# Two transformer blocks on one core: later places for three early transfers, an earlier split of the small weights, and the low parts of the experts' weights on one engine

### What does this kernel compute?

```python
def first_block(x, mem, ...):
    mem_n = rms_norm(mem, mem_norm)
    h = x
    h = h + hybrid_mixer(rms_norm(h, mix_norm[0]), w_in[0], ...)
    h = h + memory_cross_attention(rms_norm(h, cross_norm[0]), mem_n, ...)
    h = h + hierarchical_moe(rms_norm(h, moe_norm[0]), ...)
    return rms_norm(h, final_norm)

def second_block(h, ...):
    for i in range(2):
        h = h + 0.5 * _rmsnorm(_swiglu(_rmsnorm(h, g[0]), ...), g[1])
        h = h + _rmsnorm(attention_i(_rmsnorm(h, g[2])), g[3])
        h = h + 0.5 * _rmsnorm(_swiglu(_rmsnorm(h, g[4]), ...), g[5])
```

### What does the change do?

Three early transfers move. The load of `mem` (1 MB) leaves ScalarE's queue for the main one, behind chunks 4 and 5, and `fox_gain` and `gla_gain` (256 KB each) go behind it, with semaphores of their own. ScalarE issues the next gains after it has taken `gg`. VectorE splits `w_small` ahead of chunk 3 and ahead of the copy of `mixc`. VectorE makes the last quarter of chunk 0's low part, which GpSimd made. In the experts `lo_cut` is the whole width, so that VectorE makes the low parts alone; GpSimd counts these chunks at once.

```diff
-MIX_LOADS = 9
+MIX_LOADS = 7
 def lo_cut(n):
-    return LO_V + 128 if START["moe"] <= n < START["ffn1_0"] else LO_V
+    return CHUNK if START["moe"] <= n < START["ffn1_0"] else LO_V
...
             sp.dma_start(mask_words[:, :], a["masks"]).then_inc(mixw_landed, 16)
-            sp.dma_start(fox_gain, row(a["fox_out_gain"][0], 512)).then_inc(mixw_landed, 16)
-            sp.dma_start(gla_gain, row(a["gla_out_gain"][0], 512)).then_inc(mixw_landed, 16)
             load(3, columns(w_in, 4, OFF["gqk"]))
-            for name in PROJ[2:6]:
+            projection("gv")
+            sp.wait_ge(turned, 4)
+            sp.dma_start(mem[:, :, :], a["mem"][0].rearrange("(t p) c -> p t c", p=P)).then_inc(mem_landed, 16)
+            sp.dma_start(gla_gain, row(a["gla_out_gain"][0], 512)).then_inc(gla_gain_landed, 16)
+            sp.dma_start(fox_gain, row(a["fox_out_gain"][0], 512)).then_inc(fox_gain_landed, 16)
+            for name in PROJ[3:6]:
                 projection(name)
...
             take_turn("mix", 3)
-            act.dma_start(mem[:, :, :], a["mem"][0].rearrange("(t p) c -> p t c", p=P)).then_inc(mem_landed, 16)
             split_through(2)
...
+            take_projection("gg")
             load_gains(NORM_AT["mix"] + 2)
-            take_projection("gg")
...
-            first_parts((2,))
+            first_parts((2, 3))
             take_turn("mix", 1)
...
-            split_through(PROJ_CHUNK["gqk"] + 1)
-
+            split_through(PROJ_CHUNK["gqk"])
             dve.wait_ge(mixw_landed, 16 * MIX_LOADS)
+            split_small(w_small, w_small_parts)
             dve.tensor_copy(mixc_r, mixc[:, 0:2 * P])
-            split_small(w_small, w_small_parts)
             split_through(PROJ_CHUNK["gqk"] + 2)
...
-            pool.wait_ge(hi_done, 1)
-            pool.tensor_tensor(w_lo[:, 0, 1536:2048], raw[:, 0, 1536:2048], w_hi[:, 0, 1536:2048].bitcast(F32),
-                               ALU.subtract).then_inc(lo_p_done, 1)
+            pool.sem_inc(lo_p_done, 1)
...
-            split_through(START["cross_out"] + 3)
+            split_through(START["moe"] - 1)
             inverse_rms("moe")
-            swiglu("moe")
+            pool.sem_inc(lo_p_done, START["ffn1_0"] - START["moe"])
+            ahead[0] = START["ffn1_0"]
             split_through(START["moe"] + 3 * MOE_GROUPS + 1)
```

More of the change, by code:

```diff
@@ L337, in two_blocks @@
         first_landed, first_hi, first_lo = [sem(f"first_landed{k}") for k in range(4)], sem("first_hi"), sem("first_lo")
+        gla_gain_landed, fox_gain_landed = sem("gla_gain_landed"), sem("fox_gain_landed")
         ident_landed, first_gain = sem("ident_landed"), sem("first_gain")
@@ L1274, in first_projection @@
                             if (half, t) == (0, 0):
[L1275 to L1278, removed]
+                                pe.wait_ge(first_lo if k < 3 else lo_v_done, k + 1 if k < 3 else 1)
                             c = slice(512 * k, 512 * k + 512)
@@ L2155, in take_fox @@
                 dve.wait_ge(head_rstd, g + 1)
+                dve.wait_ge(fox_gain_landed, 16)
                 out_ = y[:, g, 0:512]
@@ L2430, in first_parts @@
                 for k in ks:
-                    dve.wait_ge(first_hi, k + 1)
+                    dve.wait_ge(first_hi if k < 3 else hi_done, k + 1 if k < 3 else 1)
                     c = slice(512 * k, 512 * k + 512)
                     dve.tensor_tensor(w_lo[:, 0, c], raw[:, 0, c], w_hi[:, 0, c].bitcast(F32),
-                                      ALU.subtract).then_inc(first_lo if k < 2 else lo_v_done, 1)
+                                      ALU.subtract).then_inc(first_lo if k < 3 else lo_v_done, 1)
             def first_input(i):
@@ L2865, in _ @@
             split_through(PROJ_CHUNK["xv"] + 1)
+            pool.wait_ge(gla_gain_landed, 16)
             pool.wait_ge(gla_o_out, 1)
```

### Where does the old version spend its time?

How to read it: one execution, slowest core, us unless ns; L and a number is a source line. 1 busy time by engine, 2 the same in 40 slices (tenths; PEclk the granted TensorE clock), 3 DMA queues, 4 the chain that set the end, 5 groups by cost and what they waited for, 6 DMA issues and landing times.

```text
span 1587.4 us, 20907 instructions
## 1 busy us (share of the span) xinstructions
PE 1507.0 (95%) x7237; PEld 1226.2 (77%) x7237; DVE 903.3 (57%) x1030; ACT 805.5 (51%) x932; POOL 883.5 (56%) x439
## 2 busy tenths in 40 slices
PE   4989888999999989999998999999999999999998
PEld 3767777677877768888776788887888777878886
DVE  4364667997777763334757733346333575763333
ACT  4443444776767654444547544435444445654443
POOL 3354622679999965555533555556555552165553
PEclk8889998999999999999999999999999999999999
DMA  9533343999899966555542676556556563265540
GB/s 315 183 108 119 95 136 120 309 348 355 307 348 345 336 229 205 187 185 186 192 153 80 212 241 193 187 189 198 185 186 191 170 221 107 75 201 190 185 159 27
DMA packets 186984, 315.71 MB, mean 199 GB/s; under 512 B 14736, under 2 KB 105504, under 8 KB 186784
## 3 DMA queue, kind: packets, MB, share of 16 engines
q1 hardware_dynamic: 180960, 301.74, 57.2%
q10 hardware_dynamic: 5952, 13.00, 2.4%
HBM read 313.65 MB, written 1.05 MB: 198 GB/s over the span
## 4 chain that ended last, share of the span: by engine, by line
PE 82%; DVE 8%; issue 3%; ACT 2%; POOL 2%; SPq 1%; DMA 1%; DVEq 0%; POOLq 0%; ACTq 0%
PE psum L591 18%; PE psum L593 18%; PE psum L592 18%; PE psum L825 5%; PE psum L827 5%; PE psum L826 5%; DVE sb_w_lo L1982 3%; PE psum L964 2%; PE psum L966 1%; PE psum L965 1%; PE psum L799 1%; PE psum L1197 1%; ACT sb_w_hi L1531 1%; PE psum L1119 1%; PE psum L637 1%
## 5 line engine op out<-in xcount | busy, mean ns | idle before, releaser
L2764 POOL TENSOR_TENSOR sb_w_lo<-sb_raw,sb_w_hi 128x768 fp32r<-128x768 f32 (+1 forms) x273 | 775.5, 2851 | 564.4 <-ACT sb_w_hi L1531 564.2
L1982 DVE TENSOR_TENSOR sb_w_lo<-sb_raw,sb_w_hi 128x1280 fp32r<-128x1280 f32 (+1 forms) x283 | 510.8, 1809 | 338.7 <-ACT sb_w_hi L1531 337.7
L1531 ACT ACTIVATE sb_w_hi<-sb_raw 128x2048 fp32r<-128x2048 f32 x283 | 541.7, 1915 | 272.5 <-PE psum L593 129.7
L591 PE MATMUL psum<-sb_w_hi,sb_x_hi 128*128 128x512 f32 x1344 | 537.2, 400 | 8.3 <-DVE sb_x_lo L2009 5.1
L593 PE MATMUL psum<-sb_w_hi,sb_x_lo 128*128 128x512 f32 x1344 | 525.4, 391 | 0.0
L592 PE MATMUL psum<-sb_w_lo,sb_x_hi 128*128 128x512 f32 x1344 | 525.3, 391 | 0.0
L591 PEld LDWEIGHTS psum<-sb_w_hi,sb_x_hi 128*128 128x128 f32 x1344 | 253.5, 189 | 67.3 <-DVE sb_x_lo L2009 7.2
L593 PEld LDWEIGHTS psum<-sb_w_hi,sb_x_lo 128*128 128x128 f32 x1344 | 253.2, 188 | 54.7
L592 PEld LDWEIGHTS psum<-sb_w_lo,sb_x_hi 128*128 128x128 f32 x1344 | 253.9, 189 | 48.8
L825 PE MATMUL psum<-sb_w_hi,sb_h_r 128*128 128x512 f32 x348 | 136.3, 392 | 0.4
L827 PE MATMUL psum<-sb_w_hi,sb_h_r 128*128 128x512 f32 x348 | 135.5, 389 | 0.0
(11 more groups left out here) (322 smaller groups left out, 1384.5 us busy)
## 6 DMA issues: line engine op xcount, KB each, us to landing
sb_raw<-ffn_wg SPq DMA_DIRECT2D x88, 512.0 KB, 4.0
sb_raw<-ffn_wu SPq DMA_DIRECT2D x88, 512.0 KB, 5.0
sb_raw<-ffn_wd SPq DMA_DIRECT2D x88, 512.0 KB, 4.3
sb_raw<-w_expert_gate SPq DMA_DIRECT2D x64, 512.0 KB, 4.0
sb_raw<-w_expert_up SPq DMA_DIRECT2D x64, 512.0 KB, 5.0
sb_raw<-w_expert_down SPq DMA_DIRECT2D x64, 512.0 KB, 4.5
sb_raw<-diff_w_in SPq DMA_DIRECT2D x24, 512.0 KB, 4.5
sb_raw<-na_w_in SPq DMA_DIRECT2D x24, 512.0 KB, 4.5
```

Of the source, the lines that this page charges most:

```text
L591: pe.matmul(bank, xh, wh, start=first, stop=False)
L1531: act.activation(w_hi[:, n % SPLIT, :], raw[:, n % RAW, :], ACT.Copy).then_inc(hi_done, 1)
L1982: dve.tensor_tensor(w_lo[:, n % SPLIT, 0:lo_cut(n)], raw[:, n % RAW, 0:lo_cut(n)], w_hi[:, n % SPLIT, 0:lo_cut(n)].bitcast(F32), ALU.subtr ...
L2764: pool.tensor_tensor(w_lo[:, n % SPLIT, lo_cut(n):CHUNK], raw[:, n % RAW, lo_cut(n):CHUNK], w_hi[:, n % SPLIT, lo_cut(n):CHUNK].bitcast(F3 ...
```

### How fast was the old version?

| what | value |
|---|---|
| median time | 1587.81 us |
| the profiled execution: its time, its span | 1589.15 us, 1587.4 us |
| busy in the span: TensorE, VectorE, ScalarE, GpSimd | 95%, 57%, 51%, 56% |
| the second half of chunk 3 (1 MB in two transfers): on the chain of waits from 20.42 us, landed 12.30 us later | 32.72 us |
| then on that chain: ScalarE's high part, VectorE's low part, VectorE's copy of `mixc` | 1.92, 1.49, 1.81 us |
| the queue's issue of the two transfers of `w_small` | 5.00 and 3.26 us |
| first matmuls of the small projection, then of `gqk` | 38.70 us, 43.98 us |
| the experts' low parts in 320 to 520 us: VectorE 1408 wide, GpSimd 640 wide (mean of 66 each) | 2103 ns, 2814 ns |
| waits of the load queue for a raw buffer in 285 to 560 us: for GpSimd, for VectorE | 126.4 us, 41.8 us |

### What happened to the run time?

The edit saved 1.1% of the run time.

The median fell from 1587.41 us (four runs) to 1570.93 us (four runs, 1564.62 to 1571.74): 16.5 us by the medians. The ratio is 0.9888, with a 95% interval of 0.9861 to 0.9914, thus 14 to 22 us. The profiled execution took 1570.20 us, with a span of 1568.4 us. The profiled execution of the kernel before took 1589.15 us, 1.7 us above that median, so that a lead read between the two traces (19.0 us at the end) is larger than the gain by the medians.

A forecast was written before the change was run, and what follows sets the result against it. The prediction took TensorE's 13.50 us wait as the start's loss, and nearly full TensorE and transfers as the experts' bound. 11 us from the start plus 5 less 1 from the experts made 15 us: 1573 us, from 1565 to 1582 us.

The forecast's parts named there:

- 4 us net from the experts: Experts' stage: 5 us from faster chunks, less 1 us for the wider low parts amid the routing.
- TensorE idles 13.5 us because VectorE splits the small weights behind chunk 3: Start, after `gg`: with the split ahead of chunk 3, the small projection starts within 1 to 3 us of `gg`'s end.
- A small projection of 5.3 us: Start, between `gg` and `gqk`: the small projection was taken to last 5.3 us.
- 11 of it reach the end: Start: later weights have slack in the transfers, so 11 of the 13.5 us reach the kernel's end.
- VectorE alone needs 2.3 us for a whole low part and is not the limit: Experts: whole low part about 2.3 us with GpSimd idle; VectorE some 15.3 us an expert against about 18 us.
- the predicted way to a slower kernel: Experts: transfers' traffic, not GpSimd, slows VectorE; 24 us over 96 chunks, ending near 1601 us; chance of slower 0.05.
- The transfers at 357 GB/s set the floor, 2.94 us for a chunk: Experts: at 357 GB/s a chunk takes 2.94 instead of about 3.05 us, at most some 10 us over 96 chunks.
- 5 us from the experts: Experts: 5 us counted of the at most some 10 us that faster chunks could bring.
- 1 us lost to the wider low parts amid the routing: Routing: VectorE's wider low parts there cost 1 us, taken off the experts' 5 us.

The follow-up runs named there:

- the start alone: The changed kernel with the experts' low parts shared by VectorE and GpSimd again, as before the change: 1575.8 us against 1586.85 us, ratio 0.9929.
- the experts' part alone: The kernel before, with only the experts' low parts made whole by VectorE without GpSimd and the start left as it was: 1580.12 us, ratio 0.9959.

### Why was the prediction right, and where a step of it was not?

The prediction was 1573 us, as a sum of 11 us from the start and 4 us net from the experts; measured were 1570.93 us, 16.5 us less than before by the medians. The main cause is the start, where TensorE no longer idles 13.50 us ahead of the small projection: with the start alone the kernel gained 11.05 us (1575.8 against 1586.85 us). With the low parts of the experts' weights on VectorE alone it gained 6.7 us (1580.12 us).

- *TensorE idles 13.5 us because VectorE splits the small weights behind chunk 3.* Right in what it removed: the small projection started at 24.93 us instead of 38.70 us, without any wait. But the wait had two causes in series. With VectorE's order alone turned round, chunk 3 still landed at 32.2 us and held the second half of `gqk` and VectorE's following steps; with the transfers alone moved, chunk 3 landed at 24.9 us and the split behind it still cost TensorE 5.62 us. At the end of `gqk`, the projection behind the small one, the order was worth 7.7 us, the transfers 9.2 us, both 16.4 us.
- *A small projection of 5.3 us.* It took 2.75 us (5.08 us before, by the timeline). Before, it came after an idle stretch of 13.5 us and its 24 matmuls of 256 columns stood 0.21 us apart; now it follows `gg`, the projection ahead of it, directly, at 0.11 to 0.12 us. The granted clock of the first 40 us rose from 0.84 to 1.00 (full is 2.4 GHz, the lower level 1.2 GHz). So the lead at `gqk` was 16.1 us, more than the wait itself.
- *11 of it reach the end.* Right as a number, 11.05 us, but not for the reason given, slack in the later transfers, and so in part by luck: both the lead and the loss were larger than forecast. With the start alone the trace had a lead of 16.2 us at the experts, and 3.3 us of it were lost in the experts' stage, where VectorE and GpSimd shared the low parts: 1.8 us because the stretch in which VectorE sets the pace became longer, and 1.6 us in one step in which the granted clock fell to 0.70. (The other 1.8 us down to 11.05 us lie in the profiled executions, which are not the median ones.) With the whole change VectorE's stretch is gone; its trace lost 4.3 us of the lead between 157 and 209 us, at a granted clock of 0.80 and 0.83 in part of it, where the run with the start alone went at 1.00 and lost nothing.
- *VectorE alone needs 2.3 us for a whole low part and is not the limit.* Right: 2290 ns. That GpSimd and not the transfers had slowed VectorE was shown by a kernel in which GpSimd ran an unused subtraction of 512 columns beside each low part, with nobody waiting for it: VectorE took 2853 ns, and the kernel 1609.65 us. This also disposes of the predicted way to a slower kernel, VectorE held up by the traffic of the transfers: they ran faster than before, at 366 to 376 GB/s, and beside them VectorE took those 2290 ns. The Trainium skill says under "SBUF — State Buffer", in "Who interferes with whom", that a VectorE instruction with two SBUF inputs contends with a GpSimd instruction that reads SBUF; the trace agrees, with 1408 columns at 1.62 us alone and 2.84 to 2.98 us beside GpSimd.
- *The transfers at 357 GB/s set the floor, 2.94 us for a chunk.* This step failed. 357 GB/s was the rate at which the buffers came free, not the most that the transfers can do: after the change an expert takes 16.8 us, 2.80 us for each of six chunks, at 366 to 376 GB/s, and the load queue still waits for buffers (160.0 us in 270 to 540 us). What held the experts before was VectorE (18.0 us an expert, its low parts at 2.6 to 2.9 us each without a pause) and later GpSimd (17.4 us, 2.92 us each without a pause). What holds them after the change is TensorE, whose 72 matmuls and four transposes fill the 16.8 us. TensorE's busy time of 39.3 to 40 of 40 us hid this, since the modelled ends of pipelined matmuls overlap: it showed 39.3 us busy in 320 to 360 us at 18.0 us an expert, and 20.0 of 20 us at 16.8 us after the change.
- *5 us from the experts.* 8.7 us were gained over the sixteen experts, and 2.9 us given back at the end of the stage, where TensorE waits for VectorE and the granted clock fell to 0.71 and 0.72; 5.8 us are left. The 5 us were near this by luck, two errors that cancel: a floor set too high and a loss not seen. The loss goes with the execution: at the same place the kernel with the experts' part alone gave back 1.4 us (34.4 us), and the one with the transfers alone, which still shares the low parts, 2.5 us (35.5 us).
- *1 us lost to the wider low parts amid the routing.* Too much: from the same attention step of the stage before to the first hidden layer the two kernels with whole low parts took 59.46 and 59.50 us, and the two with shared ones 59.31 and 59.30 us, so it cost some 0.2 us.

### What carries over to other kernels?

Two engines that each subtract from SBUF at the same time may be no faster than one: here 2.9 us shared and 2.29 us alone, so compare the same instruction with the neighbour idle before splitting work by width. An engine without a pause over several chunks is a limit even where another is called 98% busy, and a transfer rate that goes with the rate of freed buffers is no ceiling. When a wait ends by a transfer and by an engine's order in series, taking away one shows the other: at the end of `gqk` they gave 7.7 and 9.2 us alone and 16.4 us together. At the end of the kernel the medians gave 3.3, 2.8 and 11.05 us, as later stages and the clock took their share, so read such a gain where it arises too.

### What did the runs show of the hardware that was not expected?

- After waits of TensorE the granted clock differs between executions of like work: in the third 6 us from the last expert's hidden layer it was 1.00 with the start alone, 0.71 after the whole change, 0.73 with the experts' part alone and 0.66 with the transfers alone, in each case after the same chain of short products and waits. In the next 6 us it was 1.00, 0.72, 0.99 and 0.77, and the stretch to the next stage took 33.0, 35.9, 34.4 and 35.5 us.
- This goes with the scatter of the times: of the four executions after the change one took 1564.62 us at a mean granted clock of 0.990, and the others 1570.20 to 1571.74 us at 0.986. Which waits bring the lower level in an execution was not tried.
- A copy of 256 columns on VectorE (`mixc`, L2461 before) took 1.90 us beside a low part of GpSimd and 0.29 us without one.
